# The expert stage of a hybrid decoder step: rows turned by VectorE instead of TensorE, and a third buffer for gate weights

## The edit

An expert's 160 rows, main and rest together, are loaded by four DMAs instead of one and its share of a rest tile: DMA `a` brings columns 256a to 256a+255 of all 160 rows to the 32 partitions of quadrant `a`, as five blocks of 32 rows. VectorE then turns 32x32 blocks, in two instructions for each expert, and writes straight into `xall`, so that TensorE's transposes, ScalarE's copies and the separate rest tiles are gone. `xall` has three places instead of five, and rows are turned two experts ahead, at the end of VectorE's work for an expert. The gate matmuls wait for the first or second half of the turned rows. Gate weights have three buffers in place of two, and are loaded three experts ahead. The diff, cut to its core:

```diff
             at = 7 * DW
-            xg = [arena[:, at + D * n:at + D * (n + 1)] for n in range(2)]
-            xr = arena[:, at + 2 * D:at + 3 * D]
-            ys = [arena[:, at + D * (3 + n):at + D * (4 + n)] for n in range(2)]
-            yr = arena[:, at + 5 * D:at + 6 * D]
-            sil = [arena[:, at + 6 * D + 2 * CAP * n:at + 6 * D + 2 * CAP * (n + 1)] for n in range(2)]
-            assert at + 6 * D + 4 * CAP <= AR
+            QD, NB = D // 4, CAP // 32
+            xg = [arena[:, at + QD * NB * n:at + QD * NB * (n + 1)].rearrange("p (b d) -> p b d", b=NB) for n in range(2)]
+            at += 2 * QD * NB
+            ys = [arena[:, at + D * n:at + D * (n + 1)] for n in range(2)]
+            yr = arena[:, at + 2 * D:at + 3 * D]
+            sil = [arena[:, at + 3 * D + 2 * CAP * n:at + 3 * D + 2 * CAP * (n + 1)] for n in range(2)]
+            assert at + 3 * D + 4 * CAP <= AR
             mall = mixT[:, :, :].rearrange("p k t -> p (k t)")
-            xall = mall[:, 0:5 * KD * CAP].rearrange("p (s k n) -> p s k n", s=5, k=KD)
-            at = 5 * KD * CAP
+            XB = 3
+            xall = mall[:, 0:XB * KD * CAP].rearrange("p (s k n) -> p s k n", s=XB, k=KD)
+            at = XB * KD * CAP
             hid = [mall[:, at + 2 * CAP * n:at + 2 * CAP * (n + 1)].rearrange("p (j n) -> p j n", j=2) for n in range(6)]
+            at += 6 * 2 * CAP
+            w_gt = [w_gu[0][:, 0:DW], w_gu[1][:, 0:DW], mall[:, at:at + DW]]
             gate_src = A["w_gate"][0].rearrange("e (p k) f -> e p (k f)", p=P)
...
+            def quarter_rows(e, a):
+                return (x_slots[e * CAP:(e + 1) * CAP, QD * a:QD * (a + 1)]
+                        .rearrange("(b i) d -> i b d", i=32))
...
                                      ).then_inc(s_vl, 16)
 
                 def load_gate(e):
-                    if e >= 2:
-                        sp.wait_ge(s_gt, e - 1)
-                    sp.dma_start(w_gu[e % 2][:, 0:DW], gate_src[e]).then_inc(s_gw[e % 2], 16)
+                    if e >= 3:
+                        sp.wait_ge(s_gt, e - 2)
+                    sp.dma_start(w_gt[e % 3], gate_src[e]).then_inc(s_gw[e % 3], 16)
 
                 def load_up(e):
                     if e >= 2:
...
                 def load_rows(e):
                     if e >= 2:
-                        sp.wait_ge(s_xt, 2 * turn_no(e - 2) + 2)
-                    sp.dma_start(xg[e % 2], x_slots[e * CAP:e * CAP + MAIN, :]).then_inc(s_xg[e % 2], 16)
-
-                def load_rest(g):
-                    if g >= 1:
-                        sp.wait_ge(s_xt, 2 * (5 * (g - 1)) + 2)
-                    for n in range(4 if g else 2):
-                        at = (4 * g + n) * CAP + MAIN
-                        sp.dma_start(xr[REM * n:REM * (n + 1), :], x_slots[at:at + REM, :]).then_inc(s_xr, 16)
+                        sp.wait_ge(s_xt, 2 * (e - 2) + 2)
+                    for a in range(4 if e else 2):
+                        sp.dma_start(xg[e % 2][32 * a:32 * a + 32, :, :], quarter_rows(e, a)).then_inc(s_xg[e % 2], 16)
 
                 def store(e):
                     sp.wait_ge(s_yA, out_no(e) + 1)
...
                 load_rows(1)
+                load_gate(2)
 
                 sp.wait_ge(s_tb, 1)
                 load_down(2)
                 load_down(3)
                 load_down(4)
                 for e in range(E):
-                    if e % 4 == 0 and e // 4 + 1 < E // 4:
-                        load_rest(e // 4 + 1)
-                    if e >= 1 and e + 1 < E:
-                        load_rows(e + 1)
                     if e + 2 < E:
-                        load_gate(e + 2)
+                        load_rows(e + 2)
+                    if e + 3 < E:
+                        load_gate(e + 3)
                     if e >= 5 and e % 4 == 1:
                         store_rest((e - 5) // 4)
                     for n in range(5, E):
...
                                                 start=(j == 0), stop=(j == 1))
                         last.then_inc(s_od, 1)
 
-                def turn_rows(no, src):
-                    for half in range(2):
-                        if no >= 1:
-                            pe.wait_ge(s_xc, 2 * no - 1 + half)
-                        for k in range(4):
-                            last = T.transpose(bank[4 + half][:, k * P:(k + 1) * P], src[:, 4 * half + k::KD], ident[:, :])
-                        last.then_inc(s_xt, 1)
-
                 def gate_or_up(e, which):
+                    w = w_gu[e % 2][:, DW:2 * DW] if which else w_gt[e % 3]
                     for j in range(2):
                         for k in range(KD):
+                            if which == 0 and j == 0 and k % 4 == 0:
+                                pe.wait_ge(s_xt, 2 * e + k // 4 + 1)
                             last = T.matmul(bank[2 * (e % 2) + which][:, CAP * j:CAP * (j + 1)],
-                                            w_gu[e % 2][:, DW * which + k * DE + j * P:DW * which + k * DE + (j + 1) * P],
-                                            xall[:, e % 5, k, :], start=(k == 0), stop=(k == KD - 1))
+                                            w[:, k * DE + j * P:k * DE + (j + 1) * P],
+                                            xall[:, e % XB, k, :], start=(k == 0), stop=(k == KD - 1))
                     return last
 
                 def down(e):
@@ -2413,15 +2403,10 @@
                 route(NT - 1)
                 ranks(3)
                 for n in range(8):
-                    T.matmul(bank[n % 2], ident[:, :], mixT[:, 0, 0:512], start=True, stop=True)
-
-                pe.wait_ge(s_xr, 64)
-                turn_rows(0, xr)
-                pe.wait_ge(s_xg[0], 16)
-                turn_rows(1, xg[0])
+                    T.matmul(bank[n % 2], ident[:, :], mixT[:, 7, 0:512], start=True, stop=True)
+
                 for e in range(E):
-                    pe.wait_ge(s_gw[e % 2], 16 * (e // 2 + 1))
-                    pe.wait_ge(s_xc, 2 * turn_no(e) + 2)
+                    pe.wait_ge(s_gw[e % 3], 16 * (e // 3 + 1))
                     if e >= 2:
                         pe.wait_ge(s_hid, e - 1)
                     gate_or_up(e, 0).then_inc(s_gt, 1)
...
                         down_rest((e - 5) // 4)
                     pe.wait_ge(s_uw[e % 2], 16 * (e // 2 + 1))
                     gate_or_up(e, 1).then_inc(s_up, 1)
-                    if e % 4 == 3 and e + 1 < E:
-                        g = e // 4 + 1
-                        pe.wait_ge(s_xr, 64 * (g + 1))
-                        turn_rows(5 * g, xr)
-                    if e + 1 < E:
-                        pe.wait_ge(s_xg[(e + 1) % 2], 16 * ((e + 1) // 2 + 1))
-                        turn_rows(turn_no(e + 1), xg[(e + 1) % 2])
                     if e >= 1:
...
                 centre(NT - 1)
 
-                def copy_rows(e):
-                    for half in range(2):
-                        act.wait_ge(s_xt, 2 * turn_no(e) + half + 1)
-                        S.copy(xall[:, e % 5, 4 * half:4 * half + 4, 0:MAIN],
-                               bank[4 + half].rearrange("p (k n) -> p k n", k=4)).then_inc(s_xc, 1)
-
-                def copy_rest(g):
-                    for half in range(2):
-                        act.wait_ge(s_xt, 2 * 5 * g + half + 1)
-                        src = bank[4 + half].rearrange("p (k n) -> p k n", k=4)
-                        for n in range(4):
-                            last = S.copy(xall[:, (4 * g + n) % 5, 4 * half:4 * half + 4, MAIN:CAP],
-                                          src[:, :, REM * n:REM * (n + 1)])
-                        last.then_inc(s_xc, 1)
-
...
                 act.wait_ge(s_sct, 16 * 2 * NT)
-                for n in range(2, 4):
-                    at = n * CAP + MAIN
-                    act.dma_start(xr[REM * n:REM * (n + 1), :], x_slots[at:at + REM, :]).then_inc(s_xr, 16)
-                copy_rest(0)
-                copy_rows(0)
+                for a in range(2, 4):
+                    act.dma_start(xg[0][32 * a:32 * a + 32, :, :], quarter_rows(0, a)).then_inc(s_xg[0], 16)
                 for e in range(E):
                     act.wait_ge(s_gt, e + 1)
                     if e >= 2:
@@ -2591,10 +2551,6 @@
                         if g >= 1:
                             act.wait_ge(s_yr, 64 * g)
                         low(out_no(4 * g + 3) + 1, yr)
-                    if e % 4 == 3 and e + 1 < E:
-                        copy_rest(e // 4 + 1)
-                    if e + 1 < E:
-                        copy_rows(e + 1)
                     if e >= 1:
                         if e >= 3:
                             act.wait_ge(s_yo[(e - 1) % 2], 16 * ((e - 1) // 2))
...
                     dve.wait_ge(s_dn, no + 1)
                     V.tensor_copy(dst[:, 512:D], bank[out_bank(no) + 1]).then_inc(s_yD, 1)
 
+                def turn_rows(e):
+                    dve.wait_ge(s_xg[e % 2], 64 * (e // 2 + 1))
+                    if e >= XB:
```

(22 more changed lines are left out.)

## What the kernel has to compute

```python
def moe(h, w_router, b_router, w_gate, w_up, w_down):   # 16 experts, inner width 256
    aff = jax.nn.sigmoid(h.astype(f32) @ w_router.astype(f32))
    biased = aff + b_router.astype(f32)
    gscore = lax.top_k(biased.reshape(n, N_EXPERT_GROUPS, EXPERTS_PER_GROUP), 2)[0].sum(-1)
    gsel = jnp.argmax(gscore, axis=-1)
    ...
    _, idx = lax.top_k(jnp.where(in_group, biased, NEG_INF), TOP_K)      # TOP_K = 2
    ...
    a = jnp.einsum('nd,edf->nef', h, w_gate)
    b = jnp.einsum('nd,edf->nef', h, w_up)
    hid = jax.nn.silu(a) * b * gates[..., None].astype(h.dtype)
    return jnp.einsum('nef,efd->nd', hid, w_down)
```

## The kernel as it stood

| what | value |
|---|---|
| median of 3 runs | 1002.22 us (998.3 to 1003.92) |
| span of the profiled execution | 996.7 us |
| busy in it: PE, DVE, ACT, POOL | 915.8, 433.9, 322.1, 213.4 us |
| granted TensorE clock | full in nearly all slices, lower at two places |
| HBM read, written | 113.76 MB, 59.24 MB |

### Its profile

How to read it: one execution, slowest core, us unless ns; L and a number is a source line. 1 busy time by engine, 2 the same in 40 slices (tenths; PEclk the granted TensorE clock), 3 DMA queues, 4 the chain that set the end, 5 groups by cost and what they waited for, 6 DMA issues and landing times. The chain is left out here.

```text
span 996.7 us, 13885 instructions
## 1 busy us (share of the span) xinstructions
PE 915.8 (92%) x5085; PEld 582.6 (58%) x5085; DVE 433.9 (44%) x1309; ACT 322.1 (32%) x652; POOL 213.4 (21%) x299
## 2 busy tenths in 40 slices
PE   4999999999999999998799999996799999999785
PEld 4655645555556665566554454443788787878431
DVE  4689799613444344446533326648000100001157
ACT  6751515613233333335423234331212121111223
POOL 3088000012002147741011000422000000000155
PEclk9999999999999999999999999997799999999988
DMA  9540000454983016317342121466967888967294
GB/s 231 164 173 1 2 0 2 139 189 140 421 351 109 1 66 212 127 43 275 111 168 58 42 72 45 169 263 228 304 224 252 307 317 271 379 234 265 85 385 156
DMA packets 63854, 173.89 MB, mean 174 GB/s; under 512 B 17432, under 2 KB 26703, under 8 KB 58279
## 3 DMA queue, kind: packets, MB, share of 16 engines
q1 hardware_dynamic: 55047, 141.37, 40.4%
q0 software_dynamic: 8544, 31.07, 8.6%
q10 hardware_dynamic: 192, 0.52, 0.2%
HBM read 113.76 MB, written 59.24 MB: 174 GB/s over the span
## 5 line engine op out<-in xcount | busy, mean ns | idle before, releaser
L2181 PE MATMUL banks<-arena,mixT 128*128 128x512 f32 x288 | 130.5, 599 | 0.0
L1492 PE MATMUL banks<-xT,arena 128*128 128x384 f32 (+1 forms) x384 | 123.8, 478 | 6.0 <-DVE mx L1703 4.1
L1492 PEld LDWEIGHTS banks<-xT,arena 128*128 128x128 f32 x384 | 71.4, 190 | 56.3 <-DVE mx L1703 11.5
L2181 PEld LDWEIGHTS banks<-arena,mixT 128*128 128x128 f32 x288 | 52.7, 192 | 55.4 <-issue 55.4
L1611 ACT ACTIVATE arena<-arena,mx 128x128 f32<-128x128 f32 (+8 forms) x72 | 58.5, 813 | 75.9 <-DVE mx L1703 75.4
L2348 PEld LDWEIGHTS banks<-mixT,v_tok 128*128 128x128 f32 x512 | 72.5, 195 | 4.5 <-issue 4.5
L2348 PEld LDWEIGHTS banks<-mixT,arena 128*128 128x128 f32 x512 | 70.4, 190 | 6.8 <-issue 6.8
L2348 PE MATMUL banks<-mixT,v_tok 128*128 128x160 f32 x512 | 73.1, 305 | 0.8 <-ACT mixT L2562 0.8
L2348 PE MATMUL banks<-mixT,arena 128*128 128x160 f32 x512 | 71.7, 300 | 0.8 <-ACT mixT L2562 0.8
L2719 POOL DMA_INDIRECT arena<-y_park,slot_s x18 | 17.1, 949 | 254.6 <-DMA y_park<-arena 249.4
L3011 DVE TENSOR_TENSOR mixT<-arena,banks 128x320 f32<-128x320 f32 x16 | 7.8, 488 | 129.8 <-PE banks L2348 129.8
(11 more groups left out here) (420 smaller groups left out, 1349.1 us busy)
## 6 DMA issues: line engine op xcount, KB each, us to landing
arena<-in_w_down SPq DMA_DIRECT2D x16, 1024.0 KB, 8.6
x_slots<-xT SPq DMA_DIRECT2D x4, 2048.0 KB, 13.9
y_park<-xT SPq DMA_DIRECT2D x4, 2048.0 KB, 30.4
v_tok<-in_w_gate SPq DMA_DIRECT2D x8, 1024.0 KB, 6.2
v_tok<-in_w_up SPq DMA_DIRECT2D x8, 1024.0 KB, 6.0
arena<-in_w_gate SPq DMA_DIRECT2D x8, 1024.0 KB, 4.9
arena<-in_w_up SPq DMA_DIRECT2D x8, 1024.0 KB, 7.2
arena<-x_slots SPq DMA_DIRECT2D x16, 512.0 KB, 5.3
```

The lines of the kernel that those rows point to most:

```text
L1492: last = T.matmul(b[:, 0:cn], w[:, k, :], xT[:, k, c0:c0 + cn], start=(k == 0), stop=(k == KD - 1))
L2181: last = T.matmul(bank[half], mixT[:, k, t * P:(t + 1) * P], w_oh[half][:, k, :], start=(k == 0), stop=(k == KD - 1))
```

## On the chip

New time over old: 0.9759, so faster.

The changed kernel took 975.44 us (median of 4 runs, 974.91 to 976.60), the kernel before 1000.26 us in the same rounds: a ratio of 0.9759, with a 95% interval of 0.9729 to 0.9788. It is faster, by 24.8 us. In the profiled executions the span went from 996.7 to 973.1 us, 23.6 us less.

A forecast was written before the change was run, and what follows sets the result against it. The prediction took TensorE to bound the expert stage. Savings of 16.0 + 2.3 + 2.5, about 21 us, less 1 us for the DMA, led to a forecast of 982 us, range 977 to 992.

The forecast's parts named there:

- 18 tiles of transposes in the expert loop: Expert loop: removing 18 transpose tiles of 0.89 us each from TensorE's queue was to save 16.0 us.
- TensorE's waits for ScalarE's copies: Three rest tiles: TensorE stood 0.78 us behind ScalarE's copies at each; removing this was to save 2.3 us.
- the 1 us charged for the DMA: Expert stage: same bytes in a shorter stage, rows in 1 KB pieces instead of 4 KB, was to cost 1 us.
- The start: Before the first gate matmul: two tiles and copies, 4.8 us, give way to VectorE's first half; 2.5 us saved.
- the copy's rate: VectorE's transposes: 0.87 us per half at the rate of its 512-element copy, more if strided reads are slower.
- a whole expert to spare: Expert loop: rows turned two experts ahead were to be ready a whole expert before they are needed.
- the strong rival at 1006 us: Every expert: small pieces saturate DMA, weights or rows late by 1.5 us beyond the gain; chance of slower 0.05.
- The third gate buffer: Gate weights in the expert stage: a third buffer was to free nothing that the path waits for.

## Review

### Why the prediction was right about the direction and 1.6 us outside its range

**The main cause.** The kernel became faster because TensorE, which is full in the expert stage and works in the order of the program, no longer carries 18 tiles of transposes in the expert loop. With those transposes put back into the changed kernel, with nothing reading or awaiting them, it took 992.75 us, where the changed kernel took 975.44 us and, beside it, 979.22 us; the loop grew by 16.75 us, of which 15.9 us are 18 tiles of 0.88 us. The prediction had 16.0 us for it. At the end it came to 17.3 and 13.5 us over the two timings. This step was right, and shown.

**TensorE's waits for ScalarE's copies: right in kind, undersized.** The prediction counted 0.78 us at each of three rest tiles, 2.3 us. They measured 3.6 us. At each of the three rest tiles it was 0.92 us, since from 754.58 to 757.27 us there are 2.69 us for 1.77 us of transposes, 2.8 us together. Before expert 1 it was 0.8 us, where no down matmuls stood between its transposes and its gate, so that TensorE waited there too (717.93 to 719.62 us). The loop, from the first gate to the last up, gained 20.3 us in all (220.99 to 200.73), so 4.4 us beside the transposes; the rest of it is 0.3 us for rows that landed late at one tile, and 0.4 us in gate and up of the first two experts, 11.14 and 8.93 us before and 10.95 and 8.69 us after. No run took these waits away alone. With the transposes back and the copies still gone, the loop was 3.5 us shorter than before, and 4.2 us without the slower first expert of that profile, which is about what these waits and the 0.3 us for late rows add up to. The failed step is this term, 2.3 us for 3.6: the rows of the chain were taken one piece at a time, where start to start gives the whole cost, and the one place without down matmuls was left out. With it failed the 1 us charged for the DMA (below). Together they are 2.3 us of the 6.6 us by which the forecast was too high; the rest is under "The level".

**The start: 2.5 us forecast, 2.9 us measured.** From the last scatter to the first gate it is 6.76 us instead of 9.63. The first half of a turn is on the path there, and it took 1.34 us and not the 0.87 us of the forecast; the loads cost 4.84 us instead of 4.37. Both were more than covered by two tiles and their copies.

**VectorE: mispriced, and it did not matter.** The forecast took the transposes at the copy's rate. A copy of 512 elements takes 0.69 us, 1.35 ns for an element; a transpose of 640 elements takes 1.32 us, 2.07 ns. Because VectorE is busy for only 5 to 7 us in 20, the 41 us of new work stay hidden. The Trainium skill, "Vector Engine (DVE) Microarchitecture Reference", section 3.8, calls the 32x32 transpose "pipelined to sustain one element per cycle per lane"; by that rule it would be no slower for an element than the copy, and the trace does not agree for these float32 reads at a stride of 32 bytes. Whether the stride or the type costs it, no run here separated. The forecast gave the rows "a whole expert to spare" (12.1 us). They had 3.1 us at expert 2, mostly 5 to 9 us later on, and 1.8 us at expert 13, because they land late: this margin, and not VectorE, is the thin one.

**The DMA: 1 us taken off for nothing, and the strong rival at 1006 us did not come.** The share rose from 0.75 to 0.93 up to about 1, and weights took 12 to 14 us to land instead of 5 to 8. But with the rows copied a second time within HBM, 9.2 MB more in pieces of 1 KB, the kernel took 978.88 us beside 979.22 us without, and the engines moved 367 to 369 GB/s at the same share near 1 where the changed kernel moves 306 to 320. So a share near 1 did not mean that no more could be moved; what fills the share, no run here shows. The Trainium skill, "DMA: Bandwidth & Descriptors", section "Measured (HBM→SBUF, 128 partitions, SWDGE, issued from GpSimd)", gives 425 GB/s for one load of 16 MB, which no run here made. The fullest slices in these traces, of some 25 us on the pages and of 0.9 us in one closer view, show 413 to 440 GB/s, close to it, and the expert stage as a whole stays below. A little of the rival is real: in one profiled execution of the changed kernel up weights took 22.39 us to land, where 19.9 us of TensorE work lie between the end of one up and the start of the up two experts later, and TensorE waited 2.4 us. The charge of 1 us was not needed in the first profile and too small in this one.

**The third gate buffer: no effect, as forecast.** With two gate buffers in the otherwise changed kernel the time was 976.42 us, and TensorE waited for no weights in its profile.

**The level.** Two timings of the same changed kernel gave 975.44 and 979.22 us, and the second lies inside the range. Of the spans' 8.4 us, 5.1 us arose before the last scatter, in untouched code: the first projection matmuls started at 38.4 instead of 34.2 us, and VectorE's waits for the prompt's rows were 15.4 instead of 10.4 us. The first pair of profiles held 1.6 us of the same kind in favour of the change. The forecast set out from 1002.22 us, the median on record for the kernel before. The loop came out 2.0 us better than forecast, the start 0.4 us, and the DMA charge gave 1.0 us back; the kernel before itself timed at 1000.26 us beside the change, 2.0 us lower. That makes 976.6 us, and the 1.2 us left is within this spread. That the time fell outside the range is thus in part the short term for the waits and the charge for the DMA, and in part the level, which is chance. The honest gain is 21.6 to 24.8 us, and a range with a lower end 5 us under the forecast was too tight for a level that moves by 4 us.

**Open.** Why weights land sooner with two gate buffers (10.9 us for up weights in one half of the buffers) or with more traffic (11.7 us) than in the two profiles of the changed kernel (14.2 and 15.7 us) was not found. Up weights with a third buffer of their own were not tried: 2048 columns of SBUF are wanted, and 512 are free in the arena.

### What to carry to other kernels

Where one in-order engine is full, what leaves its queue comes off the end at about its full price, even against more work on an engine with room: here 16 us of transposes in TensorE's loop, worth 13.5 to 17.3 us at the end, for 41 us of VectorE. Price the removed piece from the start of the piece before to the start of the piece after, not by its busy time, and look at the first pass of a loop by itself, since work that hides a wait later may not be there yet. Before fearing a DMA share near 1, look at whether the GB/s still rise when traffic is added, and at the time to landing against the slack of each buffer.

### What the runs showed of the hardware that was not expected

- VectorE's 32x32 transpose of 128x640 float32, read at a stride of 32 bytes, took 1.29 to 1.38 us in all 32 instances, 2.07 ns for an element, 1.5 times what a copy of 128x512 out of `banks` takes for an element (1.35 ns).
- Over the same 80 us stretch the rate was 320 GB/s at a DMA share of 1.01 in one kernel, and 369 GB/s at 1.04 in another.
- A single issue of an up weight load on SyncE, 0.35 us at the median of its line in that profile, took 4.96 us once, when the weight loads issued in the 15 us before it landed in 17 to 18 us at the median. Why is open.
- The first expert ran at a lower granted clock in all profiles, 0.75 to 0.82 as the mean of its gate and up against 1.00 in the second expert, and took 10.87 to 11.82 us instead of 8.69. TensorE had stood idle for 3.7 us before its first transposes in the kernel before, and for 5.1 to 7.3 us before its first gate in the others; 7.3 us of it went with 10.95 us, and 6.0 us with 11.82 us, so the length of the idle time alone does not order them.
